# Modulation panels spread over the first block, and more of a depthwise convolution on TensorE

**Trace summary.** The page is one execution under the profiler, slowest core; times in us unless marked ns, Lnnn a source line. Parts: engine busy times, 40 slices in busy tenths (PEclk is TensorE's granted clock), DMA queues, the critical chain, the costliest instruction groups (busy, mean ns, idle before and its releaser), DMA issues.

```text
span 2336.9 us, 39241 instructions
## 1 busy us (share of the span) xinstructions
PE 2207.7 (94%) x15820; PEld 1931.0 (83%) x15820; DVE 1503.0 (64%) x2404; ACT 923.8 (40%) x1438; POOL 42.0 (2%) x37
## 2 busy tenths in 40 slices
PE   6999889999989989999999979999999999899997
PEld 2655668888767789999999878789989999688997
DVE  4789664544456765576677874576686676656666
ACT  3224532222234744444344442343454343344443
POOL 0000000000003000000002000000000000000000
PEclk8999999999999999999999998999999999999999
DMA  7768222222222145545544301345545553133553
GB/s 286 262 255 308 84 72 100 90 92 98 91 81 82 54 154 180 183 169 180 188 163 163 118 29 48 107 171 180 182 152 185 184 172 129 61 135 129 187 179 118
DMA packets 93556, 338.88 MB, mean 145 GB/s; under 512 B 10224, under 2 KB 12400, under 8 KB 93168
## 3 DMA queue, kind: packets, MB, share of 16 engines
q1 hardware_dynamic: 92096, 331.84, 40.8%
q10 hardware_dynamic: 1328, 5.21, 0.6%
HBM read 335.96 MB, written 1.05 MB: 144 GB/s over the span
## 4 chain that ended last, share of the span: by engine, by line
PE 86%; DVE 7%; ACT 3%; DMA 2%; issue 1%; SPq 0%; DVEq 0%; ACTq 0%
PE ps L547 21%; PE ps L549 21%; PE ps L548 21%; PE ps L949 2%; PE ps L652 2%; DMA ring<-weights 2%; PE ps L559 1%; PE ps L1207 1%; PE ps L570 1%; DVE WS L2017 1%; PE ps L560 1%; PE ps L1029 1%; DVE RS L2418 1%; PE ps L722 1%; PE ps L897 1%
## 5 line engine op out<-in xcount | busy, mean ns | idle before, releaser
L2017 DVE TENSOR_TENSOR WS<-ring,WS 128x1024 fp32r<-128x1024 f32 x484 | 594.8, 1232 | 380.4 <-ACT WS L1487 378.8
L1487 ACT CAST WS<-ring 128x1024 fp32r<-128x1024 f32 x484 | 504.1, 1044 | 595.5 <-PE ps L549 490.9
L547 PE MATMUL ps<-HS,WS 128*128 128x256 f32 x1968 | 559.7, 284 | 2.5 <-DVE WS L2017 2.5
L549 PE MATMUL ps<-HS,WS 128*128 128x256 f32 x1968 | 556.8, 283 | 0.0
L548 PE MATMUL ps<-HS,WS 128*128 128x256 f32 x1928 | 545.6, 283 | 0.0
L547 PEld LDWEIGHTS ps<-HS,WS 128*128 128x128 f32 x1968 | 377.6, 192 | 4.8 <-DVE WS L2017 3.8
L549 PEld LDWEIGHTS ps<-HS,WS 128*128 128x128 f32 x1968 | 377.6, 192 | 0.0
L548 PEld LDWEIGHTS ps<-HS,WS 128*128 128x128 f32 x1928 | 370.1, 192 | 1.0 <-issue 1.0
L547 PE MATMUL ps<-HTS,WS 128*128 128x256 f32 x960 | 272.3, 284 | 2.4 <-DVE HTS L2097 1.6
L548 PE MATMUL ps<-HTS,WS 128*128 128x256 f32 x960 | 271.7, 283 | 0.0
L549 PE MATMUL ps<-HTS,WS 128*128 128x256 f32 x960 | 271.6, 283 | 0.0
(11 more groups left out here) (415 smaller groups left out, 3113.5 us busy)
## 6 DMA issues: line engine op xcount, KB each, us to landing
ring<-weights SPq DMA_DIRECT2D x630, 512.0 KB, 3.3
X<-xs ACTq DMA_DIRECT2D x1, 2048.0 KB, 8.7
con<-const ACTq DMA_DIRECT2D x1, 2016.0 KB, 9.4
X<-mem ACTq DMA_DIRECT2D x1, 1024.0 KB, 5.6
y<-X SPq DMA_DIRECT2D x4, 256.0 KB, 2.2
vecs<-vec SPq DMA_DIRECT2D x1, 311.5 KB, 7.4
con<-const SPq DMA_DIRECT2D x1, 130.0 KB, 8.5
```

The lines of the kernel that those rows point to most:

```text
L547: pe.matmul(dst, w[0][:, cut], upper, start=first, stop=False, skip_group_check=True)
L549: return pe.matmul(dst, w[1][:, cut], upper, start=False, stop=last, skip_group_check=True)
L1487: act.copy(WS[:, split % HALVES, 0, :], ring[:, panel % RING, :]).then_inc(uppers_ready, 1)
L2017: dve.tensor_tensor(WS[:, split % HALVES, 1, :], ring[:, panel % RING, :], WS[:, split % HALVES, 0, :].bitcast(F32), ALU.subtract).then_in ...
```

**Old kernel.**

| | us |
|---|---|
| median of 3 runs (lowest, highest) | 2348.45 (2344.05, 2350.21) |
| the profiled execution | 2338.7 |
| its span, first to last instruction | 2336.9 |
| TensorE matmuls busy | 2207.7 (94%) |
| VectorE busy | 1503.0 (64%) |
| ScalarE busy | 923.8 (40%) |

**Reference program.**

```python
for i in range(2):
    mod_l = split(silu(c) @ w_mod[i] + b_mod[i], 6)       # six vectors of 1024; mod_c likewise from c_ctx
    hl = modulate(rms_norm(xl, norm1_g[i]), mod_l[0], mod_l[1])
    if i == 0: ol = conv_module(hl, ...)                   # and the same for the context
    else:      ol = gqa_mixer(hl, hc, ...)
    xl = xl + mod_l[2] * ol
    hl = modulate(rms_norm(xl, norm2_g[i]), mod_l[3], mod_l[4])
    xl = xl + mod_l[5] * (square(relu(hl @ w_ff1[i])) @ w_ff2[i])

def conv_module(h):
    a, gate = split(h @ w_pw1, 2)                          # 1024 -> 2 x 1024
    u = depthwise_conv(a * sigmoid(gate), w_dw, 31 taps) + b_dw
    return silu(layer_norm(u, ln_g, ln_b)) @ w_pw2
```

**Patch.** The 80 panels of groups 1 to 5 are used in pairs throughout. Eight pairs lie between tiles of the first pointwise projection, five in the convolution (two in front, three among the taps), three behind the variance sums, three behind the RMS sums ahead of the feed-forward, 18 after every third tile of the feed-forward, and three behind the second RMS sums. The feed-forward's and the attention projection's panels become part of `FIRST`. Rows, transposes and adds of groups 2 to 5 move with them.

83 taps run on TensorE instead of 50: tiles 6 and 7 and 21 taps of tile 5, tile after tile in three banks. VectorE has 165 taps instead of 198, of which 68 instead of 85 lie in the pointwise stage (`GATE_TAPS` 8 and `LOWER_TAPS` 4, instead of 10 and 5).

```diff
-PW1_TURNS = 2 * KT - 1
-MODS_AT = [5 * (n // 2) + 2 * (n % 2) for n in range(PW1_TURNS + 1)]
-GATE_TAPS, LOWER_TAPS = 10, 5
-SHARED_TAPS = 12
-CONV_TILES = 6
+PW1_PAIRS, CONV_PAIRS, NORM_PAIRS = 8, 5, 3
+LN_PAIR = PW1_PAIRS + CONV_PAIRS
+N1_PAIR = LN_PAIR + NORM_PAIRS
+MLP_PAIR = N1_PAIR + NORM_PAIRS
+N2_PAIR = 5 * KT - NORM_PAIRS
+GATE_TAPS, LOWER_TAPS = 8, 4
+SHARED_TAPS = 10
+CONV_TILES = 5
+MLP_MODS = {2 + 3 * n: MLP_PAIR + n for n in range(N2_PAIR - MLP_PAIR)}
 def first_stream():
-    mods, splits = "m" * GROUP_PANELS, "s" * (2 * KT)
-    order = mods + splits[:4]
+    order = "m" * GROUP_PANELS + "s" * 4
     for n in range(2 * KT - 4):
-        order += "m" * (MODS_AT[n + 1] - MODS_AT[n]) + "s"
-    return order + "m" * (5 * GROUP_PANELS - MODS_AT[2 * KT - 4]) + "s" * KT
+        order += "mm" * (n < PW1_PAIRS) + "s"
+    order += "mm" * CONV_PAIRS + "ss" + "mm" * 2 + "s" + "mm" * (NORM_PAIRS - 2) + "s" * (KT - 3)
+    order += "sss" + "mm" * NORM_PAIRS
+    for p in range(len(MLP0)):
+        order += "mm" * (p in MLP_MODS) + "s" * (p + 3 < len(MLP0))
+    return order + "sss" + "mm" * NORM_PAIRS + "s" * (GQA_PANELS - 3)
...
-        ROWS = area(9728, 2, CHUNK)
-        SCP = area(19456, KT, 32)
+        ROWS = lambda g: area(21760, CHUNK) if g >= 3 else area(9728 + CHUNK * (g % 2), CHUNK)
+        SCP = area(21504, KT, 32)
+        ROW_AT, TURNED_AT, ADDED_AT = {15: 3, 39: 4}, {17: 3, 41: 4}, {18: 3, 42: 4}
+        TAP_BANK = lambda j: (4, 5, 1)[j - CONV_TILES]
-        MOD_BANK = (6, 5, 6, 0, 6, 0)
+        MOD_BANK = (6, 5, 6, 5, 6, 5)
...
             def mod_turned(g):
                 pe.wait_ge(act_done, at("act", f"mod_row{g}"))
+                if g:
+                    pe.wait_ge(dve_done, at("dve", f"mod{g - 1}"))
...
+            def mod_pairs(first, count=1):
+                for g, q in rest[2 * first:2 * (first + count)]:
                     mod_panel(g, q)
...
-            for n in range(MOD_PAIRS):
-                mod_panels(PW1_PANELS + 2 * n, PW1_PANELS + 2 * n + 2)
-                for i in range(taps_by(n), taps_by(n + 1)):
-                    diagonal_tap(i)
-                if n % 8 == 2:
-                    mod_turned(2 + n // 8)
+            pairs_at = {0: (PW1_PAIRS, 2), 20: (PW1_PAIRS + 2, 1), 40: (PW1_PAIRS + 3, 1), 60: (PW1_PAIRS + 4, 1)}
+            for n in range(len(taps)):
+                if n in pairs_at:
+                    mod_pairs(*pairs_at[n])
+                diagonal_tap(n)
                 mean_sums(n)
-            mod_turned(MOD_GROUPS - 1)
-            mean_sums(MOD_PAIRS)
+            mean_sums(len(taps))
             column_sums(ps[:, 2, :], lambda k: H[:, k, :], KT, "ln_var", wait=("act", "ln_sq"))
+            mod_pairs(LN_PAIR, NORM_PAIRS)
+            mod_turned(2)
...
             folded_sums("n1")
+            mod_pairs(N1_PAIR, NORM_PAIRS)
...
+                if p in MLP_MODS:
+                    mod_pairs(MLP_MODS[p])
+                if p in TURNED_AT:
+                    mod_turned(TURNED_AT[p])
             folded_sums("n2")
+            mod_pairs(N2_PAIR, NORM_PAIRS)
...
             queries(2)
+            mod_turned(5)
             queries(3)
...
             upper("pw2", 2)
+            mod_row(2)
             for k in range(KT):
                 act.wait_ge(dve_done, at("dve", f"ln_n{k}"))
...
-            for g in range(1, MOD_GROUPS):
-                mod_add(g)
+            mod_add(2)
             dve.wait_ge(dve_done, s.n)
             gain_shift(1, 0, v("norm2", 0, 8), 4)
-            gain_shift(2, 1, v("norm1", 8, 8), 1)
-            gain_shift(3, 1, v("norm2", 8, 8), 4)
...
             lowers("gqa", 3, 5)
+            mod_add(5)
+            dve.wait_ge(dve_done, s.n)
+            gain_shift(3, 1, v("norm2", 8, 8), 4)
             key_norm(0)
             lowers("gqa", 5, 7)
```

More of the change, by code:

```diff
@@ L171, in weight_stream @@
     pw1 = k_panels(a["conv_w_pw1"][0])
-    split = iter(np.concatenate([np.stack([pw1[:KT], pw1[KT:]], 1).reshape(-1, P, D), k_panels(a["conv_w_pw2"][0])]))
+    w_up, w_down = k_panels(a["w_ff1"][0]), a["w_ff2"][0].reshape(4, D, D)
+    w_down = np.concatenate([k_panels(w_down[q]) for q in range(4)])
+    qkv = a["gqa_w_qkv"][0]
+    split = iter(np.concatenate([
+        np.stack([pw1[:KT], pw1[KT:]], 1).reshape(-1, P, D), k_panels(a["conv_w_pw2"][0]),
+        np.stack([(w_up if kind == "up" else w_down)[n] for kind, n in MLP0]),
+        k_panels(qkv[:, 1024:1280]), k_panels(qkv[:, head_columns()]),
+        qkv[:, 1280:1536].reshape(2, 4, P, 256).transpose(0, 2, 1, 3).reshape(2, P, D)]))
     for kind in FIRST:
         add(next(mod if kind == "m" else split))
[L176 to L179, removed]
     def mlp(layer):
@@ L253, in matrix_taps @@
 def matrix_taps():
-    return [(tap, j) for tap in range(TAPS) for j in range(CONV_TILES, KT) if j > CONV_TILES or tap >= SHARED_TAPS]
+    return [(tap, j) for j in range(CONV_TILES, KT) for tap in range(SHARED_TAPS if j == CONV_TILES else 0, TAPS)]
 class Steps:
@@ L661, in mod_turned @@
                     dst = ps[:, 7, 32 * g + 8 * m:32 * g + 8 * m + 8].rearrange("p (c x) -> p c x", c=4)
-                    ins = pe.matmul(dst, ROWS[:, g % 2, m * P:(m + 1) * P], pick, start=True, stop=True)
+                    ins = pe.matmul(dst, ROWS(g)[:, m * P:(m + 1) * P], pick, start=True, stop=True)
                 s.step(ins.then_inc(pe_done, 1), f"mod_turned{g}")
@@ L725, in diagonal_tap @@
                 s.step(ins.then_inc(pe_done, 1), f"tap{n}")
-            order = [*range(CONV_TILES - 2), CONV_TILES + 1, CONV_TILES - 2, CONV_TILES - 1, CONV_TILES]
-            sums_at = {6: order[0:2], 16: order[2:4], MOD_PAIRS: order[4:]}
+            order = [0, 1, 2, 3, CONV_TILES + 1, CONV_TILES + 2, CONV_TILES - 1, CONV_TILES]
+            sums_at = {LAST_TAP[CONV_TILES] + 10: order[0:2], len(taps) - 9: order[2:5], len(taps): order[5:]}
             def mean_sums(n):
@@ L756, in _ @@
             folded_sums("n1")
-            split_section("mlp0", len(MLP0))
+            mod_pairs(N1_PAIR, NORM_PAIRS)
+            plan["panel", "mlp0"], plan["split", "mlp0"] = panels[0], splits[0]
             for p, (kind, t) in enumerate(MLP0):
@@ L823, in value_rows @@
                 plan["split", "gv"] = splits[0]
-            split_section("gqa", GQA_PANELS)
+            plan["panel", "gqa"], plan["split", "gqa"] = panels[0], splits[0]
             first_two((ps[:, 0, :], ps[:, 1, :]), (True, True), "gqa", conv_halves)
@@ L833, in _ @@
             query_sums(3)
+            pe.wait_ge(dve_done, at("dve", "mod5"))
             kq_rotated(1)
@@ L1555, in mod_row @@
                 if g >= 2:
-                    act.wait_ge(pe_done, at("pe", f"mod_turned{g - 2}"))
-                s.step(act.copy(ROWS[:, g % 2, :], ps[:, MOD_BANK[g], :]).then_inc(act_done, 1), f"mod_row{g}")
+                    act.wait_ge(pe_done, at("pe", f"mod_turned{g - 1 if g >= 4 else g - 2}"))
+                s.step(act.copy(ROWS(g), ps[:, MOD_BANK[g], :]).then_inc(act_done, 1), f"mod_row{g}")
             act.wait_ge(inputs_in[1], 16)
@@ L1602, in _ @@
             built = 0
-            for g in range(2, MOD_GROUPS):
-                lead = min(len(taps) * (8 * (g - 2) + 1) // MOD_PAIRS + 4, len(taps))
+            for j in range(CONV_TILES + 1, KT):
+                lead = min(LAST_TAP[j] + 5, len(taps))
                 diagonals(built, lead)
                 built = lead
[L1607 to L1611, removed]
+                act.wait_ge(pe_done, at("pe", f"tap{LAST_TAP[j]}"))
+                s.step(act.activation(CV[:, j, :], ps[:, TAP_BANK(j), :], ACT.Identity, bias=v("dw_b", j)).then_inc(act_done, 1), f"conv{j}")
             uppers("pw2", 0, 2)
@@ L1659, in _ @@
                     last_square(t - 25)
+                if p in ROW_AT:
+                    mod_row(ROW_AT[p])
             last_square(KT - 1)
@@ L1668, in _ @@
                            f"gqa_u{k}")
+            mod_row(5)
             def kq_rms(u):
@@ L2137, in mod_add @@
                 s.step(dve.tensor_tensor(MOD[:, 16 * g:16 * g + 16, :].rearrange("p (c m) x -> p c m x", c=4), turned, bias,
-                                         ALU.add).then_inc(dve_done, 1))
+                                         ALU.add).then_inc(dve_done, 1), f"mod{g}")
             for b in range(4):
@@ L2162, in _ @@
             cv = lambda j: CV[:, j, :].rearrange("p (g t) -> p g t", g=2)
[L2163 to L2166, removed]
+            alone = TAPS - SHARED_TAPS
+            taps = [(tap, j) for tap in range(TAPS) for j in (0, 1)]
+            taps += [(tap, j) for tap in range(TAPS) for j in (2, 3, 4) if j < 4 or tap < alone]
+            taps += [(tap + alone * (j < CONV_TILES), j) for tap in range(SHARED_TAPS) for j in (CONV_TILES - 1, CONV_TILES)]
             done = [0]
@@ L2272, in _ @@
                     fold_square("n2", t - 25)
+                if p in ADDED_AT:
+                    mod_add(ADDED_AT[p])
+                    if ADDED_AT[p] == 3:
```

(2 more changed lines are left out.)

53 lines of the change are left out of this document (23 added, 30 removed).

**After the run.** The kernel now needs 0.67% more time.

The changed kernel takes 2362.55 us (median; 2357.11 to 2365.03) beside 2344.83 us for the kernel before on the same chip: ratio 1.0067, 95% interval 1.0051 to 1.0084, slower by 15.7 us (12 to 20). The forecast was 10.7 us slower. The profiled execution has a span of 2361.3 us, 24.4 above that of before.

The account below looks back on a forecast made before the run. TensorE bounds the pointwise stage and feed-forward, TensorE and VectorE the convolution; -14.0 - 7.7 + 3.1 + 2.8 + 23.4 + 3.1 = +10.7 us, giving 2359 us as a median, range 2346 to 2367.

Parts of the forecast that it names:

- The two first stages: First pointwise stage, -14.0 us as TensorE saves panels and VectorE narrowly follows; convolution stage, -7.7 us, 73.2 against 80.98.
- The feed-forward: Eighteen pairs at 1.20 us among its tiles, 21.6 us, and two transposes, 1.8 us: +23.4 us.
- The layer norm: Three pairs behind the variance sums: late panels hold ScalarE's row copy and the Silus behind it; +3.1 us (0 to 5).
- The norms: Three pairs behind each RMS sum: late panels delay the next tile, +1.4 us at each norm, +2.8 us together.
- I take no saving: At the norms: no credit for pairs holding up the clock, which would make the sum 2.8 us lower.
- one of the prediction's own signs of being wrong: Behind the norms: the first tiles starting at full clock would show the prediction wrong.
- The projection: Attention's projection: VectorE's add waits for a transpose, delaying the key norm and fourth query tile; +3.1 us (0.9 to 4).
- The sum: Whole kernel: all terms together +10.7 us, 2349.4 us profiled, 2359 us as a median of runs.
- Vanishing pairs: Rival, feed-forward: pairs between tiles cost nothing, so the kernel gets faster, 2337.5 us at zero cost; chance 0.08.
- The diagonals: Rival, convolution stage: diagonals set the pace, 0.07 us more a tap, together +16.5 us, 2365 us; chance 0.11.
- The free waits: Rival, norms and projection: panels land in time, clock holds, split isn't late; sum -0.2 us, 2348 us; chance 0.19.

Follow-up runs that it names:

- run 3: The kernel before with 83 taps on TensorE in three banks and its own panel schedule; 2365.3 us, ratio 1.0086.
- run 4: The changed kernel with the 50 taps of before in two banks, keeping the new panel schedule; 2379.17 us, ratio 1.0155.
- run 1: The changed kernel without the eighteen modulation pairs among the feed-forward's tiles; 2336.43 us, ratio 0.9971 to the kernel before.
- run 5: The kernel of run 2 with two pairs behind each RMS sum instead of three and twenty among the feed-forward's tiles; 2345.87 us, ratio 1.0.
- run 2: The changed kernel with group 2's transpose, row copy and add and group 5's add moved later; 2351.34 us, ratio 1.0033.
- run 6: The changed kernel with feed-forward pairs moved to the two first stages, two per norm, 60 taps, late steps, pw2's third split behind the Silus; 2333.25 us, ratio 0.9947.

**Why the prediction came out as it did.**

**The two first stages** (-14.0 and -7.7; measured -14.4 and -7.9) went by their steps. TensorE fills the first one and VectorE follows; in the second VectorE's last tap ends 67.9 us in (forecast 68.3) and TensorE's taps near the same time, and runs 3 and 4 show what happens when one of them gets the other's share.

**The feed-forward** (+23.4; measured +25.0): 1.20 us a pair was right to a hundredth, by the spacing of the pairs and by run 1. The 1.5 us on top lie behind a 2.6 us wait ahead of the last group of down tiles, which the kernel before has too; this time the clock fell behind it (0.50 from 642 on). That I hadn't counted. It is chance as far as the runs tell: this wait, 2.64 us long, stands in all eleven profiles, and the clock fell with it in seven of them, with the feed-forward of before (run 3) too, and in one of the two executions of run 5's kernel.

**The layer norm** (+3.1; measured +6.4) is a mis-sized term with half of the mechanism missing. The half that it had was right: panels held back by the ring, the row copy that waits for them, the Silus behind it. But the Silu came 20.5 us after the mean instead of 17.2: the variance sums lost 1.7 us to the clock, and the last pair 2.3 us. Run 2 gives back 4.3 us of the Silu's delay by moving the row's steps, and 3.0 us of the stage. What it lacked is that the third pair also stands in TensorE's own list ahead of pw2: with the row out of the way 3.4 us remain, and with two pairs (run 6) pw2's first tile starts as early after the mean as before.

**The norms** (+2.8; measured +3.2) have the right sum from two terms that were both off. The wait for panels was 3.4 and 2.9 us instead of 1.4; against it stand 1.4 and 1.7 us that the first tiles gained, since they ran at full clock. That the two errors cancel is luck. "I take no saving" failed, by one of the prediction's own signs of being wrong. The Trainium skill, "TensorE: Matmul & The Clock Gate", section "Why this matters for your kernels", which advises against idle gaps and which the prediction had weighed, was the better guide at these two norms. It doesn't settle the next case. Nine of the profiles here have pairs at the norms, with a wait of 2.4 to 2.7 us for a panel at each of the eighteen norms: the first tiles behind ran at full clock at ten of them and started at the lower clock, or fell to it, at eight. At the four norms without pairs (before, run 3), with 5.9 us of idle time, all four started at the lower clock.

**The projection** (+3.1; measured +6.1): the wait was where the forecast had it, 2.73 us ahead of the fourth query tile instead of 0.38. The rest, over 3 us, is the clock's fall with it. Run 2 takes both away, with 0.3 us left. In all four profiles that have this wait the clock fell there, and in none of the seven without it.

**The sum** was +10.7 and came out near +16 by the ratio and +18.6 by the stages; most of what the stages have over the forecast, about 3 us in the layer norm, 3 in the projection and 1.5 in the feed-forward, is time at the lower clock: stalls were priced at their length and not with the clock that falls behind them. Run 2 shows that for the projection; in the layer norm it is read from the trace alone, since in run 2 the clock fell there again. The feed-forward's 1.5 us are chance, which is part of why the stages give more than the ratio. Whether the slow variance sums are the change's stays open: behind the same wait of 2.17 us they took 8.83 us in five of the six profiles with the changed kernel's convolution stage, and 7.13 in the sixth and in the five others.

**The rivals.** Vanishing pairs fell in run 1. The diagonals don't set the pace: the convolution stage came out at the forecast's length. The free waits fell with run 2 and run 5, where 8 and 7.7 us of them could be taken back.

What stays open is what decides whether the clock falls after a wait of 2.4 to 2.7 us, and whether the last 2.4 us wait for a panel at the start of run 6's convolution stage, where three pairs meet, is worth removing; neither was tried. Run 6 also changes several things at once, and what each gives by itself was not measured.

**What to carry to other kernels.**

The price of a piece of work is what its stage gives back, not its length: a pair of panels was 1.20 us where only TensorE works, 0.61 us on average over two stages where a second engine could take other work over, and nothing in a gap, as long as its data came before the gap closed. Before work is moved, set the price at the old place against the price at the new one, and look at the ring: with four slots two pairs fit into these gaps, and the third cost more than it brought. A small add or copy that waits for such work belongs behind the work that the next tile needs, since its wait is passed on whole and the clock can fall with it.

**What the runs showed of the hardware.**

The same wait on TensorE was followed by the lower clock in some executions and not in others. Ahead of the feed-forward's last group of down tiles it was 2.64 us in all eleven profiles, and the clock fell in seven. Behind the first norm of run 5's kernel the clock was 1.00 after a wait of 2.60 us in one execution and 0.50 after 2.65 us in the next. The Trainium skill, "TensorE: Matmul & The Clock Gate", section "What's actually happening", says that the number of matmuls at the lower clock differs between runs of one kernel. It says so of the start of a kernel; the profiles here show it in the middle of one. At the places read here a fall mostly lasted 3 to 7 us and cost 1.4 to 3 us, about as much as the wait itself.

The part of the kernel that no edit touches took 1595.4 us in the profile of before, and 1600.0 and 1595.6 us in two of the changed kernel (1595.9 and 1600.4 in the two of run 5's): 4.5 us by chance, nearly a third of the effect that was to be measured.
